# Splitting each level's projection between the two score groups of the second and third gated-scan unit

## The chip, the cores and the metric

The kernel runs on one core of one Trainium2 chip. The metric is the device time of one launch in microseconds (us); it is taken from the median of several runs, and one more execution is profiled.

## What is computed

The reference is a stack of three layers over 1024 tokens of width 1024, in float32. The first two layers are alike: a normalisation, one wide input projection, three branches side by side, and an output projection. The third layer is of another kind (a convolution, a linear recurrence and 32 routed experts); the change does not touch it.

Two of the three branches of the first two layers are bidirectional gated scans: a state is multiplied by a gate and gets an outer product of key and value at each token, once from the left and once from the right.

```python
def bidir_scan(q, k_f, k_b, v, lg_f, lg_b):
    flip = lambda t: jnp.flip(t, axis=2)
    o_f = chunked_gated_scan(q, k_f, v, lg_f)
    o_b = flip(chunked_gated_scan(flip(q), flip(k_b), flip(v), flip(lg_b)))
    return o_f + o_b
```

The first branch has 4 heads with keys of 32, the other has 4 heads with keys of 64. The third branch is a softmax attention; it needs the rotated queries and keys that the scan stage also projects.

## The kernel before

`gated_scans` (called once for each of the two layers; its tiles are named `u_gs_...` in the first and `v_gs_...` in the second) handles the scan heads in three units: unit 0 has the four heads of 32, unit 1 and unit 2 have two heads of 64 each. In the text they are the first, second and third unit.

A unit works through eight levels, v = 0 to 7. At level 0 the scores inside the smallest blocks are computed, and at each level v the scores between neighbouring blocks of 2^(v-1) tokens. The work of a level v above 0 is spread over three engines:

- TensorE waits until the level before has been stepped and the mixed keys are there (L464, L465), computes the scores in groups of half of the rows (L447 in `scores`), and then a projection that has nothing to do with the level (`project`, L401 or L405). The projections fill time that would be idle.
- VectorE copies the first group of scores through a mask (L717), does the step of the level (L702, L703, L705: it multiplies totals, keys and queries by gates), and copies the second group. The step waits for the scores of both groups, since it overwrites the keys and queries that they read. In the third unit it also rotates a piece of a query or key (`turned`, L783 to L787).
- ScalarE mixes the keys of the next level (L615, once the step is done), and then empties the bank of the projection of the level before (L558 to L562, L572, L94).

The first unit has four heads in four groups, and its levels already have another order, in which the projection is cut in two: `four_scores` of one half of the rows (L426), `project(b, 0)`, `four_scores` of the other half, `project(b, 1)`. The second and the third unit have two groups a level, one for each half of the rows (NG = 2), and do both groups first and the whole projection behind them.

`project(b, part)` waits for its bank and its weights, and does eight matmuls of 128x512 that add up (names A and g, L405) or, for four tiles of tokens, eight of 128x128 (names v and G, L401). With `part` 0 it does a quarter: two of the eight steps, or one of the four tiles; with `part` 1 the other three quarters, and only then signals that the projection is done. The wait for the bank is left out in part 1.

```python
                    for k in (range(2), range(2, KT))[part] if part is not None else range(KT):
                        last = nc.tensor.matmul(out[0:w, :], wt[:, n % SCAN_RING, k, 0:w], half(hT[:, k], f),
                                                start=(k == 0), stop=(k == KT - 1))
```

Each level has one projection in `between`: in the second unit v2, g2, G2 and v3 with two halves each, in the third unit the eight pieces A0 to A3. Scores go to a ring of three banks `gs_p`, projections to a pair of banks `gs_b`. One matmul instruction of float32 appears as two records in the profile: a projection as 16 records (L405) or 64 (L401), the two score groups of a level as 32 records (L447), or 64 at level 0 (L443), which has two products for each. The score matmuls of the second and third unit read 64 rows, so two of them run beside each other in the array; those of the first unit read 32 rows, and four run beside each other. The projections use all 128 rows.

The order of the instructions on each engine is written out by hand, and engines wait for each other by counting semaphores. SyncE loads the projections' weights into a ring of four (L359), each as soon as the projection four loads earlier is done.

Of the kernel before, what the change touches and what calls it, by code (L numbers as in the profile page):

```python
# [241 lines left out]
def gated_scans(nc, S, ctx, tag, l, w_in, wa2, wt, s_w, hT, other, vt, gt, qk, y_dram, K, cols):  # L242
# [13 lines left out]
    between = (singles("v0", "v1", "g0", "g1"), singles("v2", "g2", "G2", "v3"),  # L256
               [[b] for b in turns])
# [66 lines left out]
    def half(ap, f):  # L324
        return ap[:, f * HALF:(f + 1) * HALF]
# [48 lines left out]
    def tensor(pe):  # L374
        ident = K[:, K_ID:K_ID + P]

        def project(b, part=None):

            name, f = b
            i = bank_no[b]  # L380
            if i >= 2 and part != 1:
                bank_read.wait(pe, banks[i - 2])
            out = pb[i % 2]
            if name in ("f0", "b0"):
                bank_read.wait(pe, ("a0", f))
                pe.wait_ge(s_wa, 16)
                d = "fb".index(name[0])
                last = nc.tensor.matmul(out[:], wa[:, d * P:(d + 1) * P], half(ats, f), start=True, stop=True)
            else:
                n, w = load_no[name], width[name]  # L390
                pe.wait_ge(s_w[n % SCAN_RING], 16 * (n // SCAN_RING + 1))
                if name == "a0":
                    for k in range(KT):
                        g = slice(w * (k % 4), w * (k % 4 + 1))
                        last = nc.tensor.matmul(out[g, :], wt[:, n % SCAN_RING, k, 0:w], half(hT[:, k], f),
                                                start=(k < 4), stop=(k >= 4))
                elif name[0] in "vG":
                    for i in ((0,), range(1, 4))[part] if part is not None else range(4):
                        t = 4 * f + i
                        for k in range(KT):  # L400
                            last = nc.tensor.matmul(out[:, i * P:(i + 1) * P], hT[:, k, t * P:(t + 1) * P],  # L401
                                                    wt[:, n % SCAN_RING, k, :], start=(k == 0), stop=(k == KT - 1))
                else:
# [3 lines that stand above are left out]
            if part != 0:  # L407
                last.then_inc(proj_done.sem, 1)

        def four_scores(u, v, f):  # L410

            dk = units[u]["dk"]
            gs = [g for g in range(NG[u]) if groups[u][g][0] == f]
            for g in gs:
                slot_free(pe, "s", u, v, g)
            outs = [slot("s", u, v, g)[:, h] for g in gs for h in range(2)]
            for i in range(4):
                at = (4 * f + i) * P
                for arr in (KF, KB) if v == 0 else (QB,):
                    for h, out in enumerate(outs):  # L420
                        a = h * dk
                        if v == 0:
                            last = nc.tensor.matmul(out[:, i * P:(i + 1) * P], x[a:a + dk, arr, at:at + P],
                                                    q[a:a + dk, at:at + P], start=(arr == KF), stop=(arr == KB))
                        else:
                            last = nc.tensor.matmul(out[:, i * P:(i + 1) * P], km[v % 2][a:a + dk, at:at + P],  # L426
                                                    crossed(x, (a, dk), QB, QF, at, P, 2 ** (v - 1)), start=True, stop=True)
                        if i == 3 and arr != KF and h % 2:
                            last.then_inc(scored.sem, 1)
# [23 lines left out]
        for u in range(NU):  # L453
            un = units[u]
            dk = un["dk"]
            for v in range(LEVELS + 1):
                if v == 0:
                    if u:
                        keys_ready.wait(pe, u)
                        bank_read.wait(pe, (f"q{u}", 1))  # L460
                    else:
                        bank_read.wait(pe, ("q0", 1))
                else:
                    stepped.wait(pe, (u, v - 1))  # L464
                    mixed.wait(pe, (u, v))  # L465
                if un["heads"] == 4:
                    for f in range(2):
                        four_scores(u, v, f)
                        project(between[u][v][0], f)
                    continue  # L470
                for g in range(NG[u]):
                    scores(u, v, g)
                for b in between[u][v]:
                    project(b)
            stepped.wait(pe, (u, LEVELS))
            bank_read.wait(pe, (un["v"], 1))
            for d in range(2):
                slot_free(pe, "k", u, d)
                out = slot("k", u, d)
                for t in range(TT):  # L480
                    last = nc.tensor.transpose(out[:, t // 4, (t % 4) * P:(t % 4 + 1) * P],
                                               x[:, (KF, KB)[d], t * P:(t + 1) * P], ident)
                last.then_inc(k_turned.sem, 1)
            for b in at_end[u][0]:
                project(b)
            w = un["nv"] * P
            later = list(at_end[u][1])
            for j, (d, c0, c1) in enumerate(u_slots[u]):
                k_tok.wait(pe, (u, d))
                if j == 3:  # L490
                    project(later.pop(0))
                slot_free(pe, "u", u, j)
                out = slot("u", u, j)
                flat = out[:].rearrange("p a n -> p (a n)")
                for c in range(c0, c1):
                    last = nc.tensor.matmul(flat[:, (c - c0) * w:(c - c0 + 1) * w], km[d][:, c * P:(c + 1) * P],
                                            vs[:, c, un["vcol"]:un["vcol"] + w], start=True, stop=True)
                last.then_inc(U_sum.sem, 1)
            for b in later:
                project(b)  # L500
            states_done.wait(pe, u)
            for g in range(NG[u]):
                copied.wait(pe, (u, LEVELS, g))
            for vt in range(un["nv"]):
                slot_free(pe, "o", u, vt)
                out = slot("o", u, vt)
                for t in range(TT):
                    cols_ = slice((t % 4) * P, (t % 4 + 1) * P)
                    for hh in range(2):
                        h = 2 * vt + hh  # L510
                        vc = un["vcol"] + h * GLA_DV
                        last = nc.tensor.matmul(out[64 * hh:64 * hh + 64, t // 4, cols_], vs[:, t, vc:vc + GLA_DV],
                                                At[:, h, t * P:(t + 1) * P], start=True, stop=False)
                    for d, edge, before in ((0, 0, t - 1), (1, TT - 1, t + 1)):
                        if t == edge:
                            continue
                        for hh in range(2):
                            h = 2 * vt + hh
                            rr = slice(h * dk, (h + 1) * dk)
                            last = nc.tensor.matmul(out[64 * hh:64 * hh + 64, t // 4, cols_], St[rr, d, before, :],  # L520
                                                    x[rr, (QF, QB)[d], t * P:(t + 1) * P], start=False,
                                                    stop=(d == 1 or t == TT - 1))
                last.then_inc(o_sum.sem, 1)
            for vt in range(un["nv"] if u < NU - 1 else 0):
                for b in after_out[u][vt]:
                    project(b)
                norm_sum(pe, u, vt)
            for b in after_norm[u]:
                project(b)
# [303 lines left out]
    def gates_free(sp):  # L833
# [3 lines left out]

    last = fin[-1]
    return Scans(sync, gpsimd, tensor, scalar, vector, tail, lambda pe: norm_sum(pe, *last), lambda act: norm_root(act, *last),
                 norm_scale, scores_free, projection_free, turned_free, raw_free, weights_free, states_free, gates_free)  # L840

# [2208 lines left out]
```

## Time and profile before

| what | us |
|---|---|
| median of 3 runs | 2931.45 (2930.86 to 2932.03) |
| the profiled execution: its time | 2933.51 |
| its span from the first to the last instruction | 2931.6 |
| TensorE busy | 2810.0 |
| VectorE busy | 1269.5 |
| ScalarE busy | 851.7 |

The profiled execution took 2.06 us longer than the median, and 1.91 us of its time lie outside the span. Busy times are of one engine; engines work at the same time. Matmuls are pipelined, so that the record of one reaches into the next: what a matmul takes in a row of them is read from the distance of the starts.

### The profile page before, as it was taken

The page shows a single profiled execution, that of the slowest core. Times are in us where ns is not written, and L with a number is a line of the kernel's source. Part 1 is how long each engine was busy: PE and PEld are TensorE (multiplying, and loading weights), DVE is VectorE, ACT ScalarE, POOL GpSimd, SP SyncE. Part 2 cuts the span into 40 slices and gives each one's busy share as a digit, 9 for nine tenths or more (in the row PEclk, how much of TensorE's full clock was granted, in tenths as well). Part 3 has the DMA queues.
Part 4 walks back from the last instruction along what each step waited for, and adds up shares of the span by engine and source line. Part 5 has one row for each costly group of instructions (what it writes and reads, how often), then busy time and mean ns, then how long its engine had stood idle before and what let it go on. Part 6 is the DMA issues. An engine that isn't in the chain of part 4 may idle for free. (4 is left out here: it accounts for less than half of the span.)

```text
span 2931.6 us, 34678 instructions
## 1 busy us (share of the span) xinstructions
PE 2810.0 (96%) x14126; PEld 1533.5 (52%) x14126; DVE 1269.5 (43%) x1824; ACT 851.7 (29%) x1307; POOL 250.5 (9%) x365
## 2 busy tenths in 40 slices
PE   8999999999999999999999979999998999998978
PEld 4666865456554766865466534434554343433334
DVE  2363527578531453437678515894232101100144
ACT  1412124456421312124466421534012001000022
POOL 0000000001120000000001220900001000000030
PEclk9999999999999999999999999999999999999989
DMA  3110101102122111110110113151219999999951
GB/s 136 32 30 24 43 17 35 45 28 101 44 79 67 27 27 44 30 36 22 58 41 32 45 67 120 36 193 60 105 61 407 417 378 413 399 393 403 412 212 72
DMA packets 141182, 380.42 MB, mean 130 GB/s; under 512 B 10464, under 2 KB 82144, under 8 KB 116320
## 3 DMA queue, kind: packets, MB, share of 16 engines
q1 hardware_dynamic: 127056, 327.86, 30.0%
q0 software_dynamic: 6912, 25.17, 2.3%
q10 hardware_dynamic: 7056, 25.17, 2.1%
q8 instruction: 114, 1.87, 0.3%
q14 instruction: 44, 0.36, 0.0%
HBM read 327.83 MB, written 50.33 MB: 129 GB/s over the span
## 5 line engine op out<-in xcount | busy, mean ns | idle before, releaser
L2475 PE MATMUL ex_p<-arena,ex_xT 128*32 128x512 f32 (+2 forms) x1696 | 339.8, 597 | 11.5 <-DMA arena<-in_w 10.4
L2475 PEld LDWEIGHTS ex_p<-arena,ex_xT 128*32 128x32 f32 (+2 forms) x1696 | 121.5, 133 | 213.0 <-issue 211.5
L405 PE MATMUL u_gs_b<-side,gs_w 128*128 128x512 f32 x512 | 226.3, 596 | 0.0
L405 PE MATMUL v_gs_b<-side,gs_w 128*128 128x512 f32 x512 | 226.3, 596 | 0.0
L1694 PE MATMUL mx_p<-hT,arena 128*128 128x512 f32 x512 | 220.5, 592 | 0.5 <-DMA arena<-in_w_in 0.5
L2551 DVE TENSOR_TENSOR ex_h<-ex_p,ex_s 128x512 f32<-128x512 f32 x24 | 26.9, 1121 | 361.7 <-ACT ex_s L2529 361.7
L2498 PE MATMUL ex_py<-arena,ex_hT 128*32 128x512 f32 (+2 forms) x848 | 169.5, 594 | 0.8 <-ACT ex_hT L2535 0.8
L1694 PEld LDWEIGHTS mx_p<-hT,arena 128*128 128x128 f32 x512 | 97.1, 190 | 122.2 <-issue 121.5
L405 PEld LDWEIGHTS u_gs_b<-side,gs_w 128*128 128x128 f32 x512 | 95.3, 190 | 113.5 <-issue 110.3
L405 PEld LDWEIGHTS v_gs_b<-side,gs_w 128*128 128x128 f32 x512 | 95.3, 190 | 113.5 <-issue 110.4
L2093 PE MATMUL ex_py<-arena 128*128 128x512 f32 x256 | 114.7, 607 | 4.9 <-PEq L2936 3.5
L401 PE MATMUL u_gs_b<-gs_w,side 128*128 128x128 f32 x1024 | 118.9, 276 | 0.0
L401 PE MATMUL v_gs_b<-gs_w,side 128*128 128x128 f32 x1024 | 118.9, 276 | 0.0
L401 PEld LDWEIGHTS v_gs_b<-gs_w,side 128*128 128x128 f32 x1024 | 116.0, 192 | 3.5 <-issue 1.6
L401 PEld LDWEIGHTS u_gs_b<-gs_w,side 128*128 128x128 f32 x1024 | 116.0, 192 | 3.5 <-issue 1.6
L1830 DVE SCALAR_TENSOR_TENSOR mx_pc<-arena,cols,mx_pc 128x1024 f32<-128x1024 f32 x90 | 116.1, 1290 | 3.1
L2753 PE MATMUL fn_pg<-arena 128*128 128x512 f32 x256 | 113.3, 601 | 1.1 <-ACT arena L2793 1.1
L2529 ACT ACTIVATE ex_s<-ex_p 128x512 f32<-128x512 f32 x24 | 14.4, 598 | 331.2 <-PE ex_p L2475 331.2
L2498 PEld LDWEIGHTS ex_py<-arena,ex_hT 128*32 128x32 f32 (+2 forms) x848 | 58.7, 132 | 94.8 <-issue 93.8
L717 DVE COPY_PREDICATED side<-consts,v_gs_p 128x1024 f32<-128x1024 int32 x56 | 71.8, 1308 | 67.3 <-PE v_gs_p L447 45.6
L717 DVE COPY_PREDICATED side<-consts,u_gs_p 128x1024 f32<-128x1024 int32 x56 | 71.8, 1310 | 67.0 <-PE u_gs_p L447 45.8
L2557 DVE COPY ex_y<-ex_py 128x1024 f32<-128x1024 f32 x23 | 28.2, 1225 | 140.8 <-PE ex_py L2498 140.8
(543 smaller groups left out, 4395.1 us busy)
## 6 DMA issues: line engine op xcount, KB each, us to landing
arena<-in_w SPq DMA_DIRECT2D x192, 1024.0 KB, 20.2
gs_w<-in_w_in SPq DMA_DIRECT2D x48, 512.0 KB, 4.1
slot_results<-ex_y ACTq DMA_DIRECT2D x24, 512.0 KB, 8.4
side<-in_w_out SPq DMA_DIRECT2D x8, 1024.0 KB, 11.0
x_layers<-gs_w SPq DMA_DIRECT2D x16, 512.0 KB, 2.9
arena<-x_layers SPq DMA_DIRECT2D x16, 512.0 KB, 5.5
arena<-in_w_in SPq DMA_DIRECT2D x16, 512.0 KB, 4.1
slot_results<-zero_row SPq DMA_DIRECT2D x1, 8192.0 KB, 23.8
```

Source lines behind the costliest of these rows:

```text
L401: last = nc.tensor.matmul(out[:, i * P:(i + 1) * P], hT[:, k, t * P:(t + 1) * P], wt[:, n % SCAN_RING, k, :], start=(k == 0), stop=(k == K ...
L405: last = nc.tensor.matmul(out[0:w, :], wt[:, n % SCAN_RING, k, 0:w], half(hT[:, k], f), start=(k == 0), stop=(k == KT - 1))
L717: V.copy_predicated(At[:, 2 * hp:2 * hp + 2, f * HALF:(f + 1) * HALF].rearrange("p h (i t) -> p h i t", t=P), mask.unsqueeze(1).unsqueeze( ...
L1694: last = nc.tensor.matmul(bank(b)[:], wt[:, i % 4, k, :], half(hT[:, k], f), start=(k == 0), stop=(k == KT - 1))
L1830: ins = nc.vector.scalar_tensor_tensor(acc, src, conv_col(tap, j), acc, ALU.mult, ALU.add)
L2093: last = nc.tensor.matmul(p_op[:, f * HALF:(f + 1) * HALF], y_of(k)[:, t * P:(t + 1) * P], w_out[:, k, f * HALF:(f + 1) * HALF], start=(k ...
L2475: last = nc.tensor.matmul(ps[c:c + width, :], xT[:, b % 2, k, c:c + width], w13(n, j, k), start=(k == 0), stop=(k == KT - 1))
L2498: last = nc.tensor.matmul(p_y[c:c + width, f * HALF:(f + 1) * HALF], hidT[:, b % 2, k, c:c + width], w2_(n, k, f), start=(k == 0), stop=(k ...
L2529: nc.scalar.activation(sil[:], p_1[:], ACT.Silu).then_inc(h_act, 1)
L2551: nc.vector.tensor_tensor(hid[:].rearrange("p (k c) -> p k c", k=FT), by_part(p_3[:], FT), by_part(sil[:], FT), ALU.mult).then_inc(h_mul, 1)
L2557: nc.vector.tensor_copy(ye[:, (b - 1) % 2], p_y[:]).then_inc(y_read, 1)
L2753: return nc.tensor.matmul(p_g[t % 2][:, f * HALF:(f + 1) * HALF], xT[:, t % 2, k, :], wg[:, k, f * HALF:(f + 1) * HALF], start=(k == 0), s ...
```

## The change

In the levels of the second and third unit the whole projection behind both score groups becomes: group 0, a quarter of the projection, group 1, three quarters of the projection. It concerns eight levels in each of two units in each of two layers, 32 in all. `between[u][v]` has one projection in each of these levels, and `g` is 0 or 1.

```diff
@@ -470,8 +470,7 @@
                     continue
                 for g in range(NG[u]):
                     scores(u, v, g)
-                for b in between[u][v]:
-                    project(b)
+                    project(between[u][v][0], g)
             stepped.wait(pe, (u, LEVELS))
             bank_read.wait(pe, (un["v"], 1))
             for d in range(2):
```

## Rows read from the trace of the kernel before

**Rows 1.** The page: busy time, share of the span, instructions.

```profile
PE 2810.0 (96%) x14126; PEld 1533.5 (52%) x14126; DVE 1269.5 (43%) x1824; ACT 851.7 (29%) x1307; POOL 250.5 (9%) x365
```

**Rows 2.** Windows: the third unit's levels in both layers (length, busy time, clock).

```profile
437.60:512.70 75.10, 75.10 (x417) 41.38 (x417) 55.99 (x58) 31.30 (x45) 0.53 (x1) 1.00 0.13 36
...
1306.30:1381.40 75.10, 75.10 (x418) 41.38 (x417) 55.99 (x58) 31.30 (x45) 0.53 (x1) 1.00 0.13 36
```

**Rows 3.** All waits of TensorE from 289 to 513 us.

```profile
PE u_gs_p L512 <- DVEq L757: 1.2, 1, 1.2
```

**Rows 4.** Timeline of TensorE, third unit: start, length, records.

```profile
437.60 3.84 PE L443 MATMUL u_gs_p<-u_gs_q,side 64*128 64x128 f32 x64
441.37 7.13 PE L405 MATMUL u_gs_b<-side,gs_w 128*128 128x512 f32 x16
448.43 2.89 PE L447 MATMUL u_gs_p<-side,u_gs_km 64*128 64x128 f32 x32
451.25 7.13 PE L405 MATMUL u_gs_b<-side,gs_w 128*128 128x512 f32 x16
...
494.70 2.06 PE L447 MATMUL u_gs_p<-side,u_gs_km 64*128 64x128 f32 x32
496.68 7.13 PE L405 MATMUL u_gs_b<-side,gs_w 128*128 128x512 f32 x16
503.75 2.06 PE L447 MATMUL u_gs_p<-side,u_gs_km 64*128 64x128 f32 x32
505.73 7.13 PE L405 MATMUL u_gs_b<-side,gs_w 128*128 128x512 f32 x16
512.70 1.91 PE L481 MATMUL u_gs_p<-consts,side 128*128 128x128 f32 x16
```

**Rows 5.** Timeline of TensorE, second unit: a projection of 128x128 matmuls.

```profile
331.11 7.41 PE L401 MATMUL u_gs_b<-gs_w,side 128*128 128x128 f32 x64
338.45 2.06 PE L447 MATMUL u_gs_p<-side,u_gs_km 64*128 64x128 f32 x32
```

**Rows 6.** Timeline of TensorE, first unit, whose projections are cut in two.

```profile
146.42 2.05 PE L401 MATMUL u_gs_b<-gs_w,side 128*128 128x128 f32 x16
148.40 1.17 PE L426 MATMUL u_gs_p<-side,u_gs_km 32*128 32x128 f32 x32
149.51 5.62 PE L401 MATMUL u_gs_b<-gs_w,side 128*128 128x128 f32 x48
155.06 1.17 PE L426 MATMUL u_gs_p<-side,u_gs_km 32*128 32x128 f32 x32
156.17 1.98 PE L405 MATMUL u_gs_b<-side,gs_w 128*128 128x512 f32 x4
158.08 1.17 PE L426 MATMUL u_gs_p<-side,u_gs_km 32*128 32x128 f32 x32
159.18 5.42 PE L405 MATMUL u_gs_b<-side,gs_w 128*128 128x512 f32 x12
164.53 1.17 PE L426 MATMUL u_gs_p<-side,u_gs_km 32*128 32x128 f32 x32
```

**Rows 7.** Timeline of all engines, third unit: SyncE, VectorE and ScalarE.

```profile
437.70 21.09 SPq L359 DMA_DIRECT2D gs_w<-in_w_in  x4
...
451.37 1.23 DVE L702 TENSOR_TENSOR u_gs_T<-u_gs_f 128x1024 f32<-128x1024 f32 x1
...
454.96 1.18 ACT L615 ACTIVATE u_gs_km<-side 128x1024 f32<-128x1024 f32 x1 [3.42 <-DVEq L707]
...
486.42 2.39 ACT L94 ACTIVATE u_gs_ra<-u_gs_b 32x512 f32<-32x512 f32 x4
...
495.90 1.30 DVE L717 COPY_PREDICATED side<-consts,u_gs_p 128x1024 f32<-128x1024 int32 x1 [1.95 <-PE u_gs_p L447]
...
497.10 0.17 DVE L702 TENSOR_TENSOR u_gs_f<-u_gs_T 128x32 f32<-128x32 f32 x1
...
499.63 1.06 ACT L615 ACTIVATE u_gs_km<-side 128x1024 f32<-128x1024 f32 x1 [1.77 <-DVEq L707]
```

## The prediction

> **What bounds the kernel now.** I read the page first: TensorE is busy for 2810.0 of 2931.6 us, more than twice as long as VectorE [rows 1]. That is a mean over very different stages, so it doesn't settle what these levels wait for. The windows over the third unit's levels do: TensorE is busy for 75.10 of 75.10 us in the first layer and again in the second, at a granted clock of 1.00, that is at 2.4 GHz throughout [rows 2]. The list of TensorE's waits says the same of a longer stretch: from 289 to 513 us, which holds the levels of the second and the third unit, it waited once, 1.2 us at L512, and that is behind the second unit's levels [rows 3]. So in every level that the change touches TensorE is the bound, and what counts is how long its own instructions take in their new order. A shorter chain on VectorE and ScalarE would buy nothing, and a longer one costs nothing as long as it ends before TensorE is through with the projection.
>
> A busy TensorE need not be one that works at its pace, so I took lengths from the starts in its timeline. From 494.70 to 503.75 us one level takes 9.05 us: 1.98 for the two score groups, 7.07 for the projection [rows 4].
>
> **The change part by part.** *Work.* No matmul, transfer, copy or signal is added or taken away. Part 1 waits for the weights a second time, which part 0 has already had: 32 waits that are met at once, taken at nothing, since the waits in front of the transposes at L481 leave no gap at all behind a projection that ran 6.97 us, less than the 7.07 in front of scores [rows 4].
>
> *Seams on TensorE.* What is added is alternations. Before, a level goes from scores to projection and back once; afterwards twice. Scores use 64 rows of the array, projections 128, and the rows show that a stretch of either kind pays something for its ends:
> - Scores: at level 0 64 records take 3.77 us (437.60 to 441.37), at a later level 32 records take 1.98. The further 32 cost 1.79, so a stretch of 32 alone should take 1.79 and takes 1.98: 0.19 us for its ends [rows 4].
> - Projection of 512 columns: the first unit has it cut already, as 4 and 12 records. These take 1.91 (156.17 to 158.08) and 5.35 us (159.18 to 164.53), 7.26 together [rows 6], against 7.07 for the 16 in one piece [rows 4]: 0.19 us for the cut.
> - Projection of 128 columns: cut it takes 1.98 + 5.55 = 7.53 us (from 146.42 and from 149.51) [rows 6], whole 7.34 (331.11 to 338.45) [rows 5]: 0.19 us again.
>
> So a level gets 0.19 for the second stretch of scores and 0.19 for the second stretch of projection, 0.38 us. A level of the third unit would be 1.09 + 1.91 + 1.09 + 5.35 = 9.44 us (half of 1.79, and 0.19, for each group), instead of 9.05. The first unit's levels, which are ordered like this today and have the same projection, take 9.47 (155.06 to 164.53) [rows 6], which supports the sum. The ends of the scores of 64 rows are the one term not seen in this arrangement: from below, if the second group's ends were free because its waits are long met, the level pays 0.19 only; from above I take the first unit's 0.42 (9.47 less 9.05). I take 0.38, the nearer one, since in the first unit all stretches pay, though their waits are met too.
>
> The join without a change of rows is what tells the cause: the projection in front of the 128-row L481 is 0.10 us shorter than one in front of scores (6.97 against 7.07) [rows 4], although TensorE takes waits at both places. So I put the price down to the change of rows, not to the waits. The Trainium skill, in "TensorEngine Tiling (Array Packing)", section "Tiling Modes", has a rule that speaks against this change: changing the tiling mode, and not just the tile, drains the engine. The trace agrees, with its 0.10 us at that join and 0.19 for two ends. The Trainium skill has no price there; its "TensorE: Matmul & The Clock Gate", section "Single matmul latency", gives about 166 ns for the fixed part of a matmul at full clock, and 64 added changes at that would be an estimate of 10.6 us.
>
> *The chain behind the scores.* Part 0 stands ahead of group 1, and VectorE's step waits for group 1. At a late level the step starts 2.40 us behind the scores' start (497.10 after 494.70) [rows 7, 4]. Afterwards group 1 ends at 1.09 + 1.91 + 1.09 = 4.09, and 0.1 later (the copy of group 0 starts at 495.90, 0.11 after that group's 1.09) the step can start at 4.20: 1.80 later. The mixed keys, now ready at 499.63 + 1.06 = 500.69, 5.99 into the level [rows 7], come at 7.8, and TensorE asks for them at 9.43: 1.6 us are left. The tightest level is the first one, whose scores take 2.82 us (448.43 to 451.25). There the mixed keys are ready at 454.96 + 1.18 = 456.14 [rows 7], and TensorE comes to them at 458.32 (451.25 and 7.07), 2.18 later. The step, at 451.37 today, would start at 448.43 + 2.82 + 1.91 + 0.19 + 0.1 = 453.45, 2.08 later; TensorE comes 0.38 later, so 0.48 us are left. Hence this delay costs nothing; it is hidden behind the other three quarters of the projection, and without that cover a level would pay up to some 2 us. VectorE's second copy and the rotation of the third unit stand behind the delayed step and move by 1.8 us with it, into idle time: VectorE waits 1.95 us for the next scores today [rows 7], and these come 0.38 later.
>
> *Part 0 comes earlier* than the projection did, by one score group (1 to 2 us). Queued behind its waits is now group 1, and behind that the step. The bank that it needs was last emptied in the level before (for the level at 494.70 at 486.42 + 2.39 = 488.81) [rows 7], 7 us ahead. The weights of the third unit's later pieces are asked for from 437.70 on [rows 7], over 20 us before the piece of 460. SyncE and POOL are not passed by anything, and the end of each projection, which frees a weight buffer, moves only with the level. So: nothing.
>
> Sum: 32 levels x 0.38 = 12.2 us. The levels lie on TensorE's path and what follows is ordered behind them, so I see nothing that gives it back. The profiled execution of 2933.51 us would become 2945.7; it lies 2.06 above the median, and from that 2931.45 + 12.2 = 2943.6.
>
> **The rivals.** *Seams are free where waits are long met.* Then the price belongs to the head of a level, and a second alternation adds nothing: 2931.5. For it speaks that each stretch of scores in these units today starts behind a wait. Against it speaks the first unit, where the cut pieces pay 0.19 with all waits met, and L481. Also this is how the time would look if the change did not reach TensorE's order. Chance 0.07.
>
> *The chain becomes the bound.* If the step's delay is larger than worked out, by over 1.6 us at the late levels (0.5 at the first), each level grows by the excess. With 2 us instead of 0.1 from scores to step, late levels pay 0.3 and the four first ones 1.4: 28 x 0.3 + 4 x 1.4 = 14 us more, about 2958. For it speaks the thin rest of 0.48; against it that the delay is made of lengths that the rows show. Chance 0.09.
>
> *Faster.* Today's 0.38 a level may itself be the price of the wait at its head: TensorE cannot load the scores' weights ahead while it does not know whether the keys are ready. The keys are ready 2 to 3 us ahead of it today, so this needs that it loads ahead only out of a short stretch, a quarter of a projection. If it did away with all ends, 32 x 0.38 are gained: 2919.3. It decides for faster once a level falls under 9.05 less 0.18 (5.9 us over 32 levels). Against it: the first unit's levels have this arrangement and are the longer ones. Chance 0.04.
>
> **How the numbers follow.** The forecast, seams at about 0.38 and the chain hidden, has 0.80: 2943.6. Its own bounds are 0.19 and 0.42 a level, 6.1 to 13.4 us, and a little stalling at the four first levels (1 us each at most, 4 us). The range reaches from 2939 (7.5 us, 0.23 a level) to 2950 (18.5 us: 13.4, and 5 of the chain's stalls). Outside are the free seams and the faster case, and the worst of the chain. A difference of 0.2%, 5.9 us, is about what a measurement of this kernel can tell from none. Slower by more: 0.80 + 0.09 = 0.89; within: 0.07; faster: 0.04.
>
> **What would show it.** In the timeline of the changed kernel a level of the third unit should be four stretches of about 1.09, 1.91, 1.09 and 5.35 us with a period of 9.43; the second unit's 128-column levels should go from 9.32 (7.34 + 1.98) to 9.7. The step should start about 4.2 us into a late level, the mixed keys be ready 1.6 us before TensorE asks, and TensorE's waits in these stretches be as few as now. The prediction is wrong if the levels keep 9.05, or if TensorE shows idle time in front of the scores.

## The result, and the profile after

The changed kernel takes 2937.89 us (median of 6 runs, 2936.13 to 2942.74), the kernel before in the same comparison 2930.37 (6 runs, 2924.54 to 2932.03). The ratio is 1.0035, with an interval of 1.0024 to 1.0045: 7 to 13 us slower. The forecast was 12.2 us more, 2943.6 with a range of 2939 to 2950 around a median of 2931.45; the median of after is 1 us under the range's lower end, as that of before is 1 us under the one that the range was built on. The two medians are 7.5 us apart, which is about the least that the range allows; the ratio itself stands for 10 us, and the forecast price lies inside its interval.

The timeline of TensorE in the changed kernel, third unit of the first layer (start, length, records; lines behind the change are one lower than before):

```profile
440.99 2.06 PE L443 MATMUL u_gs_p<-u_gs_q,side 64*128 64x128 f32 x32
...
462.50 1.25 PE L447 MATMUL u_gs_p<-side,u_gs_km 64*128 64x128 f32 x16
...
491.01 1.16 PE L447 MATMUL u_gs_p<-side,u_gs_km 64*128 64x128 f32 x16
492.10 1.98 PE L405 MATMUL u_gs_b<-side,gs_w 128*128 128x512 f32 x4
494.01 1.16 PE L447 MATMUL u_gs_p<-side,u_gs_km 64*128 64x128 f32 x16
495.11 5.42 PE L405 MATMUL u_gs_b<-side,gs_w 128*128 128x512 f32 x12
500.45 1.16 PE L447 MATMUL u_gs_p<-side,u_gs_km 64*128 64x128 f32 x16
...
519.25 1.91 PE L480 MATMUL u_gs_p<-consts,side 128*128 128x128 f32 x16
```

A late level has four stretches of 1.09, 1.91, 1.10 and 5.34 us and takes 9.44 (491.01 to 500.45), where it took 9.05 [rows 4]. The unit's eight levels take 78.26 us (440.99 to 519.25) instead of 75.10 (437.60 to 512.70) [rows 4]: 3.16 more, 0.395 a level. The other three stretches grew alike: the second unit's from 76.76 to 79.91 us (289.58 to 366.34 before, 289.81 to 369.72 after), and in the second layer from 76.76 to 79.90 and from 75.10 to 78.25 us. Over the 32 levels that is 12.6 us. A level with a projection of 128 columns takes 9.72 us (330.93 to 340.65 in the second unit), where 9.7 was forecast.

The rows of the weight loads (engine PEld) show what happens at a join. First two from the changed kernel, then one from the kernel before:

```profile
491.01 0.97 PEld L447 LDWEIGHTS u_gs_p<-side,u_gs_km 64*128 64x128 f32 x16 [0.76 <-issue]
492.10 0.30 PEld L405 LDWEIGHTS u_gs_b<-side,gs_w 128*128 128x128 f32 x2
```

```profile
512.27 0.14 PEld L481 LDWEIGHTS u_gs_p<-consts,side 128*128 128x128 f32 x1 [0.24 <-issue]
```

Where the rows change, the first weights of a stretch are loaded when the stretch starts, not during the stretch before it: 491.01 and 492.10 are also the starts of the matmuls. At the join of 128-row stretches in front of L481 the first weights are loaded 0.43 us ahead of the first transpose (512.70 [rows 4]), though TensorE takes waits there too.

The list of TensorE's waits in the changed kernel, from 289 to 520 us, has the one row that it had before [rows 3], and the window over the third unit shows no idle time and the full clock:

```profile
PE u_gs_p L511 <- DVEq L756: 1.2, 1, 1.2
```

```profile
440.90:519.20 78.30, 78.30 (x418) 41.20 (x417) 55.97 (x57) 31.15 (x45) 0.53 (x1) 1.00 0.13 34
```

VectorE's step and ScalarE's mixed keys, from their timelines in the changed kernel:

```profile
460.86 1.17 ACT L614 ACTIVATE u_gs_km<-side 128x1024 f32<-128x1024 f32 x1 [5.53 <-DVEq L706]
...
495.22 0.23 DVE L701 TENSOR_TENSOR u_gs_T<-u_gs_f 128x64 f32<-128x64 f32 x1 [1.71 <-PE u_gs_p L447]
...
497.81 1.06 ACT L614 ACTIVATE u_gs_km<-side 128x1024 f32<-128x1024 f32 x1 [3.64 <-DVEq L706]
```

The step now starts 4.21 us into a late level (495.22 after 491.01), the mixed keys are ready at 498.87, and TensorE comes to them at 500.45, 1.58 later. In the first level above 0 they are ready at 462.03, and TensorE comes at 462.50: 0.47 us are left of the cover.

The profiled executions differ by less than the levels do: 2937.29 against 2933.51 us, 3.8. What is missing lies at another clock. Over its whole span TensorE was granted 0.983 of the full clock in the profile of before and 0.986 in that of after; 0.003 of 2930 us is some 9 us, an estimate from these rounded shares, and 8.8 us are missing. One place shows it. In the first layer's attention stage the same instructions ran in both kernels. Windows over a part of it, before (570 to 575) and after (574 to 579); the third last column is the granted clock:

```profile
570.00:575.00 5.00, 5.00 (x9) 1.88 (x8) 4.93 (x5) 0.47 (x1) 0.00 (x0) 0.64 0.00 0
```

```profile
574.00:579.00 5.00, 5.00 (x12) 2.00 (x11) 4.96 (x4) 1.22 (x3) 0.00 (x0) 1.00 0.00 0
```

and the instructions in the timelines, before and then after:

```profile
562.77 0.66 PE L1145 MATMUL u_gs_p<-consts,u_gs_f 128*128 128x128 f32 x4
564.63 0.66 PE L1145 MATMUL u_gs_p<-consts,u_gs_f 128*128 128x128 f32 x4 [1.20 <-ACT u_gs_v L1237]
...
579.18 0.60 PE L1145 MATMUL u_gs_p<-consts,u_gs_f 128*128 128x128 f32 x4
```

```profile
569.33 0.66 PE L1144 MATMUL u_gs_p<-consts,u_gs_f 128*128 128x128 f32 x4
571.18 0.66 PE L1144 MATMUL u_gs_p<-consts,u_gs_f 128*128 128x128 f32 x4 [1.19 <-ACT u_gs_v L1236]
...
582.57 0.60 PE L1144 MATMUL u_gs_p<-consts,u_gs_f 128*128 128x128 f32 x4
```

The engine waited 1.2 us in both, but only before did the clock fall to 1.2 GHz for a while; the stretch took 16.41 us there (562.77 to 579.18) and 13.24 after. Other falls differ as well: from 940 to 956 us the clock was 0.89 before and 1.00 after.

### The profile page after: what moved, and what is told of

Its sections match the earlier page's. It is cut to its first block and busy times, and to the rows that moved or that the text cites. A ratio compares the mean times of both kernels' runs of the same rounds, so it can differ in the third digit from the quotient of the medians.

```text
span 2935.4 us, 34678 instructions
## 1 busy us (share of the span) xinstructions
PE 2813.2 (96%) x14126; PEld 1530.5 (52%) x14126; DVE 1271.9 (43%) x1824; ACT 850.4 (29%) x1307; POOL 249.9 (9%) x365
## 5 line engine op out<-in xcount | busy, mean ns | idle before, releaser
L2474 PE MATMUL ex_p<-arena,ex_xT 128*32 128x512 f32 (+2 forms) x1696 | 338.3, 595 | 11.8 <-DMA arena<-in_w 10.6
```

Of the source, the lines that this page charges most:

```text
L2474: last = nc.tensor.matmul(ps[c:c + width, :], xT[:, b % 2, k, c:c + width], w13(n, j, k), start=(k == 0), stop=(k == KT - 1))
```

## The experiments

Each is compared with the kernel before, run on the same chip.

**The changed kernel again**, with more runs.

> The changed kernel as it is, timed again. If the price is the 0.39 us per level and nothing else, the scan stages of the profile are 12.5 us longer than before (6.3 in each layer), every later stage is as long as before except where the granted clock falls at another place, and the mean over more runs comes to 12 us above the kernel before. Rival: a later stage gives 3 to 5 us back whenever the scans end later; then the same stage is shorter in this profile as in the first one of the changed kernel, at the same granted clock, and the gap stays near 7.5 us.

Ratio 1.0034 (1.0021 to 1.0048), medians 2939.24 and 2930.08: 6 to 14 us slower. The profile is the expected one: the four stretches of levels take 79.90, 78.26, 79.89 and 78.26 us, as in the first profile of the changed kernel. The attention stretch takes 13.27 us (569.83 to 583.10) at the full clock, against 16.41 in the kernel before, so a stage behind the scans is indeed shorter. But that does not come from later scans: it takes 13.25 us in an experiment below that leaves the levels alone (the alternation at 128 rows, 563.89 to 577.14), and 16.44 us in one whose scans end 50 us later (three quarters first, 613.39 to 629.83). It is the clock, and the rival falls.

The 25 runs of the kernel before that this and the next three comparisons share spread from 2921.95 to 2935.29 us, so one profiled execution on each side could not have told the price of the change. The mean granted clock of each run sorts them:

| granted clock | kernel before, us | changed kernel, us | apart |
|---|---|---|---|
| 0.986 and 0.987 | 2925.3 (mean of 9 runs, 2923.72 to 2926.76) | 2939.0 (mean of 6 runs, 2938.34 to 2939.99) | 13.7 |
| 0.982 | 2933.7 (mean of 5 runs) | 2946.57 (1 run) | 12.9 |

At the same clock the kernels lie about 13 us apart: the levels' 12.6 us are there in full. The medians lie closer because 7 of the 8 runs of the changed kernel had a clock of 0.985 or more, and only 12 of the 25 of the kernel before. Whether the change itself has a part in that stays open.

**The cut without the alternation.**

```diff
-                for b in between[u][v]:
-                    project(b)
+                for part in range(2):
+                    project(between[u][v][0], part)
```

> The projection is cut in two as in the changed kernel, but both parts stand behind both score groups, so that no alternation is added. Alternation theory: no seam is added, the levels keep 9.05 and 9.32 us, the time is that of the kernel before (within 2 us). Rival, the cut itself costs (the second wait for the weights, the shorter stretches of one accumulation): the projection of a level takes 7.26 instead of 7.07 us, 6 us more in all, or 12 us if the whole price is the cut's.

Ratio 0.9996 (0.9985 to 1.0007). In its timeline a late level's projection is one stretch, and takes 7.06 us (479.41 to 486.47), and a level takes 9.05 (486.47 to 495.52):

```profile
479.41 7.13 PE L405 MATMUL u_gs_b<-side,gs_w 128*128 128x512 f32 x16
486.47 2.06 PE L447 MATMUL u_gs_p<-side,u_gs_km 64*128 64x128 f32 x32
495.52 2.06 PE L447 MATMUL u_gs_p<-side,u_gs_km 64*128 64x128 f32 x32
```

The second wait for the weights costs nothing. The parts stand next to each other here, so this run does not show what it costs to interrupt an accumulation; the alternation at 128 rows, below, does. The price is left to the order.

**The third unit alone** (`if u == 2` around the new call, the old one for the second unit).

> Only the third unit's levels are changed. Alternation theory: 16 levels at 0.39 us, 6.2 us slower than the kernel before, half the change; the second unit's levels keep 9.05 and 9.32 us, the third unit's take 9.44. Rival, the price belongs to the long cut projections of the second unit (128 columns): less than 3 us slower.

Ratio 1.0014 (1.0004 to 1.0025): 1.2 to 7.3 us, median 2933.10. The third unit's levels take 9.44 us (489.65 to 499.09), the second unit's 9.32 (331.16 to 340.48) as before. About half the price for half the levels; the time alone would not tell 3 from 6 us, the timeline does.

```profile
331.16 2.06 PE L447 MATMUL u_gs_p<-side,u_gs_km 64*128 64x128 f32 x32
...
340.48 2.06 PE L447 MATMUL u_gs_p<-side,u_gs_km 64*128 64x128 f32 x32
```

```profile
489.65 1.16 PE L447 MATMUL u_gs_p<-side,u_gs_km 64*128 64x128 f32 x16
...
499.09 1.16 PE L447 MATMUL u_gs_p<-side,u_gs_km 64*128 64x128 f32 x16
```

**Two cuts a level.** The smaller pieces of `project` and `scores` that these lines call are left out here.

```diff
...
+                scores(u, v, 0)
+                project(between[u][v][0], 0, 3)
+                scores(u, v, 1, range(2))
+                project(between[u][v][0], 1, 3)
+                scores(u, v, 1, range(2, 4))
+                project(between[u][v][0], 2, 3)
```

> A second cut in each level of the second and third unit: group 0, an eighth of the projection, the first half of group 1, another eighth, the second half of group 1, the remaining three quarters. Alternation theory: the price is paid for each alternation, so a level takes 9.05 + 2 x 0.39 = 9.83 us and the kernel is 25 us slower than before, twice the change. The chain stays hidden: the step would start 4.6 us into a late level and the mixed keys be ready at 8.2. Rival, a price for leaving the old order at all (once per level): 12 us slower. Rival, the chain becomes the bound: idle time of TensorE in front of the scores, over 30 us slower.

Ratio 1.008 (1.0061 to 1.0098): 18 to 29 us slower. A late level takes 9.84 us (487.34 to 497.18), 0.79 more than before, and TensorE does not wait in front of scores. The four stretches of levels are 25.1 us longer together, for 25 forecast. The price goes with the number of alternations.

```profile
487.34 1.16 PE L456 MATMUL u_gs_p<-side,u_gs_km 64*128 64x128 f32 x16
488.43 1.13 PE L413 MATMUL u_gs_b<-side,gs_w 128*128 128x512 f32 x2
489.48 0.72 PE L456 MATMUL u_gs_p<-side,u_gs_km 64*128 64x128 f32 x8
490.13 1.13 PE L413 MATMUL u_gs_b<-side,gs_w 128*128 128x512 f32 x2
491.19 0.71 PE L456 MATMUL u_gs_p<-side,u_gs_km 64*128 64x128 f32 x8
491.83 5.42 PE L413 MATMUL u_gs_b<-side,gs_w 128*128 128x512 f32 x12
497.18 1.16 PE L456 MATMUL u_gs_p<-side,u_gs_km 64*128 64x128 f32 x16
```

**An alternation that keeps all 128 rows.**

```diff
                 last.then_inc(k_turned.sem, 1)
-            for b in at_end[u][0]:
+                project(at_end[u][0][0], d)
+            for b in at_end[u][0][1:]:
```

> The kernel before, with one more cut elsewhere: behind the levels of each unit, the first projection is cut in two, a quarter behind the transposes of the first direction and three quarters behind those of the second. Transposes and projections both use 128 rows. If the price needs a change of the rows in use, the four stretches take as long as the uncut ones, 1.75 + 1.75 + 6.9 us in the third unit. If any alternation of two kinds of matmul costs, or any cut of a projection, they take 0.2 to 0.4 us longer.

Ratio 0.9999 (0.9985 to 1.0013); six such places are too few for the time to tell. The timeline does: transposes and projection take 8.62 us in four stretches (513.80 to 522.42), and 8.62 in the kernel before in two (512.70 [rows 4] to 521.32). (The expectation has one 1.75 too many: today's rows are 1.75 and 6.87.) Here are the four stretches and what follows, and then that row of before:

```profile
513.80 1.04 PE L481 MATMUL u_gs_p<-consts,side 128*128 128x128 f32 x8
514.67 1.88 PE L405 MATMUL u_gs_b<-side,gs_w 128*128 128x512 f32 x4
516.39 1.04 PE L481 MATMUL u_gs_p<-consts,side 128*128 128x128 f32 x8
517.26 5.32 PE L405 MATMUL u_gs_b<-side,gs_w 128*128 128x512 f32 x12
522.42 3.73 PE L497 MATMUL u_gs_p<-u_gs_v,u_gs_km 128*128 128x128 f32 x32
```

```profile
521.32 3.73 PE L496 MATMUL u_gs_p<-u_gs_v,u_gs_km 128*128 128x128 f32 x32
```

An alternation of two kinds that use the same rows is free, and so is an accumulation that other matmuls interrupt.

**Three quarters first.** Part 0 is three quarters of the projection, part 1 the last. The edit is to the changed kernel; projections of 128 columns are cut in the same way.

```diff
-                    for k in (range(2), range(2, KT))[part] ...
+                    for k in ((range(6), range(6, KT)) if much else (range(2), range(2, KT)))[part] ...
```

> As the changed kernel, with three quarters of the projection between the score groups and one quarter behind. The alternations are the same, so by them alone the time is that of the changed kernel. The chain theory says that the small first part is what keeps the step's delay hidden: group 1 ends at 1.09 + 5.35 + 1.09 = 7.53 us into a late level, the step starts at 7.6, the mixed keys are ready 3.6 us later at 11.2, and TensorE, through at 9.44, waits 1.8 us in each late level, about 2.3 in the first one of a unit. Over 32 levels that is 50 to 60 us more than the changed kernel, with idle time of TensorE at the score matmuls. Rival, the step can start on group 0: no idle time and no difference to the changed kernel.

Ratio 1.0346 (1.0329 to 1.0363): 96 to 106 us slower than before. The waits are nearly those forecast: 14 a layer in front of the scores, 27.2 us, 1.8 to 2.4 in the late levels for 1.8, and the longest 3.0 for 2.3.

```profile
PE u_gs_p L447 <- issue: 27.2, 14, 3.0
```

Both layers' waits and alternations make 54.4 + 12.6 = 67 us, and TensorE waits 2.6 us more behind the levels, at the transposes (L480). The rest was not in the forecast of 50 to 60 us over the changed kernel: in these levels the granted clock falls.

```profile
297.00:383.00 86.00, 72.58 (x562) 59.73 (x561) 33.62 (x31) 12.29 (x15) 0.02 (x1) 0.92 0.09 25
463.00:560.00 97.00, 83.27 (x385) 42.09 (x384) 49.13 (x51) 30.45 (x44) 0.53 (x1) 0.91 0.10 27
```

The second unit's stretch ran at 0.92 of the full clock and the third's at 0.91, and the second layer's likewise. By that, work worth (1 - 0.92) x 86 + (1 - 0.91) x 97 = 15.6 us at full clock was lost, 31 in two layers; it is an estimate, since the windows hold idle time too. 67 + 2.6 + 31 = 101, and the four stretches of levels are 101.3 us longer than before.

**The projection of the first unit in one piece**, the opposite of the change.

```diff
                     for f in range(2):
                         four_scores(u, v, f)
-                        project(between[u][v][0], f)
+                    project(between[u][v][0])
```

> The opposite of the change, in the first unit: its cut projections are put together again behind both pairs of score groups, in the kernel before. Alternation theory alone: 16 levels save 0.39 us, 6 us faster. But four groups share three score banks, so the second pair waits until VectorE has copied the first group, at about 2.6 us into the level instead of 1.1, and the quarter of a projection that stood there filled that time. Alternation with this wait: a level takes 2.6 + 1.1 + 7.07 = 10.8 us instead of 9.47, 21 us slower over 16 levels, with TensorE idle 1.4 us in front of the second pair, and more if the granted clock falls in the levels.

Ratio 1.0096 (1.0076 to 1.0116): 22 to 34 us slower. A level takes 10.81 us (162.80 to 173.61), with the forecast wait in front of the second pair:

```profile
162.80 1.17 PE L426 MATMUL u_gs_p<-side,u_gs_km 32*128 32x128 f32 x32
165.45 1.17 PE L426 MATMUL u_gs_p<-side,u_gs_km 32*128 32x128 f32 x32 [1.47 <-DVE side L717]
166.55 7.13 PE L405 MATMUL u_gs_b<-side,gs_w 128*128 128x512 f32 x16
173.61 1.17 PE L426 MATMUL u_gs_p<-side,u_gs_km 32*128 32x128 f32 x32
```

The first unit's levels are 12.0 us longer in the first layer and 10.4 in the second, 22.4 in all, for 21 forecast. The medians are 29 us apart, but the clocks differ here as well: 0.981 to 0.984 in these runs, 0.985 or more in five of the six of the kernel before.

So there the cut pays. The wait keeps the scores in two stretches anyway, so only the projection's 0.20 us (7.26 [rows 6] against 7.06, 173.61 less 166.55) is saved, half of what alternation alone would give, while 1.55 us stay empty between the pairs (165.45 less 162.80, less the 1.10 of a pair).

**Fewer alternations elsewhere.** In the output stage, matmuls of 128 rows (L512) and of 32 or 64 rows (L520) alternate token tile by token tile. Here they are two stretches. A score bank's first matmul then opens the accumulation for its four tiles, and the last closes it.

```diff
-                                                At[:, h, t * P:(t + 1) * P], start=True, stop=False)
+                                                At[:, h, t * P:(t + 1) * P], start=(t % 4 == 0), stop=False)
+                for t in range(TT):
+                    cols_ = slice((t % 4) * P, (t % 4 + 1) * P)
                     for d, edge, before in ((0, 0, t - 1), (1, TT - 1, t + 1)):
...
-                                                    stop=(d == 1 or t == TT - 1))
+                                                    stop=(t % 4 == 3 and (d == 1 or t == TT - 1)))
```

> The kernel before with the levels untouched; in the output stage of each unit (lines 507 to 523) the matmuls of 128 rows and those of 32 or 64 rows, which alternate token tile by token tile, are put in two stretches: all eight tiles of the one kind, then all of the other. The instructions are the same. Alternation theory: seven of eight alternations fall away in each of eight outputs (four a layer); by today's rows a tile takes 0.95 us where its records at their usual pitch of 0.11 a pair would take 0.67, so 7 x 0.28 = 2.0 us an output, 7.2 to 5.2 us, and 16 us less in all. Rival, the price belongs to the cut projections or to the waits of the levels, and plain alternation is free: no change. Rival, the output is hidden behind another engine: the stretches are shorter and TensorE waits behind them.

Ratio 0.9937 (0.9925 to 0.9949), median 2912.59: 15 to 22 us faster than the kernel before, faster than both kernels. An output took 7.18 us before (236.98 to 244.16) and takes 5.10 (238.08 to 243.18); eight of them make 16.6 us. TensorE waits in front of the outputs as before (2.7 us from 200 to 560 us, for 2.6) and not behind them, so the rival of a hidden output falls. TensorE's timeline of the first unit, before and then here:

```profile
236.98 0.44 PE L512 MATMUL u_gs_p<-side,u_gs_v 128*64 128x128 f32 x4
237.35 0.43 PE L520 MATMUL u_gs_p<-side,u_gs_S 32*64 32x128 f32 x4
...
244.16 0.44 PE L512 MATMUL u_gs_p<-side,u_gs_v 128*64 128x128 f32 x4
```

```profile
238.08 1.97 PE L512 MATMUL u_gs_p<-side,u_gs_v 128*64 128x128 f32 x32
239.98 3.27 PE L522 MATMUL u_gs_p<-side,u_gs_S 32*64 32x128 f32 x56
243.18 1.97 PE L512 MATMUL u_gs_p<-side,u_gs_v 128*64 128x128 f32 x32
```

Another reading would be that it costs time to add to columns that have just been written. Against it speaks the second stretch: there two directions still add to the same columns one behind the other, and its records take 0.057 us each (3.20 for 56), no more than the first stretch's 0.059 (1.90 for 32). The flag that opens an accumulation changed too, and was not tried by itself.

## Why the prediction was right

- *TensorE is the bound of these levels.* Right: it waits nowhere in them before or after, and every level is longer by what its own order costs.
- *0.38 us for one more alternation.* Measured 0.395 in the third unit; the term not seen before, the ends of a second stretch of 64 rows, is paid in full though its waits are long met. The lower bound of 0.19 has fallen, and the first unit's 0.42 was a little high.
- *The price belongs to the change of rows, not to the cut or the waits.* Shown by two controls, the cut without alternation and the alternation at 128 rows, which both cost nothing; and two alternations cost twice as much. The output stage shows it the other way round. At a change of rows the next weights are loaded only when the stretch starts, at the 128-row join they are loaded ahead. In every priced join the number of matmuls that run beside each other changes with the rows, and no run separates the two. The Trainium skill, in "TensorEngine Tiling (Array Packing)", section "Tiling Modes", says that a change of the tiling mode drains the engine. The trace agrees, with 0.39 us for two more changes and nothing for a join without one; no row shows the array itself. The estimate of 10.6 us in the prediction rests on the 166 ns that the Trainium skill, in "TensorE: Matmul & The Clock Gate", section "Single matmul latency", gives for a bf16 matmul; the matmuls here are float32, and the 64 added changes cost 12.6 us.
- *The chain is hidden, tightest in the first level.* Right: 0.47 us left for the 0.48 forecast, 1.58 for 1.6. Of the stalls in the first levels, for which the prediction allows 4 us in its bounds and 5 in its range, none came. With three quarters of the projection in front of group 1 the cover is gone, and TensorE waits 1.9 us a level.
- *The free-seam rival and the faster one* have fallen: the levels are longer by the full price, and the first unit's order is good for its wait, not for its seams. The faster rival laid the price on the wait at a level's head; but the weights of L481, which stand behind waits too, are loaded ahead.
- *The size of the total.* 12.2 was forecast, 12.6 is in the levels, and at the same granted clock the runs are 12.9 and 13.7 us apart. So "nothing gives it back" holds. What the sum left out is that executions of one kernel differ in their clock by as much as the change costs: that made the profiled difference 3.8 us and that of the first medians 7.5, at the very edge of the range. That this difference is not below it is in part luck; the price of a level is not.

## What to carry to other kernels

On an engine that never waits, putting a filler's pieces between matmuls of other rows only adds seams; the cut alone is free. Count the alternations between matmuls that use different rows, and take from the timeline what a stretch of each length really costs. Put matmuls that use the same rows together, even across an accumulation (here 2.1 us an output), and cut a filler only where the trace shows a wait longer than the seam. When the clock moves the total by as much as the change does, compare stage by stage in the timeline, and runs at the same granted clock.

## What the runs showed of the hardware

Changing between matmuls of 64 and 128 rows and back cost 0.39 to 0.40 us here, with stretches of 8 to 32 records of scores and 2 to 48 of a projection, and between 128 and 32 or 64 rows with 64 columns 0.30 (2.08 us for seven alternations), while changing between transposes and matmuls of 128 rows cost nothing. Where the rows changed, the first weights of a stretch were loaded at its start; in front of the transposes, behind a stretch that uses the same rows, 0.43 us ahead. With idle stretches of 1.9 us in levels of some 13 us the granted clock averaged 0.91 to 0.92; with idle stretches of 1.5 us in levels of 10.8, in the first unit's experiment, it was 0.98 in the first layer and 1.00 in the second:

```profile
129.00:215.00 86.00, 76.20 (x754) 57.71 (x755) 53.61 (x49) 13.86 (x16) 0.00 (x0) 0.98 0.10 26
1000.00:1086.00 86.00, 75.72 (x782) 56.80 (x782) 54.07 (x49) 16.15 (x19) 0.00 (x0) 1.00 0.09 21
```
